# Modulation columns by four transposes and a sum instead of four small matmuls, and one weight piece moved ahead of a group's last columns

### What does this kernel compute?

```python
mod = (silu(c) @ w_ada + b_ada)            # row for the tokens, 6 * 2048
mod_c = silu(c_ctx) @ w_ada + b_ada        # row for the context
h = rms_norm(x, g_attn) * (1.0 + sc_a) + sh_a
hc = rms_norm(ctx, g_attn) * (1.0 + csc_a) + csh_a
pl, pc = h @ w_in, hc @ w_in               # 256 x 2048 by 2048 x 4928, each
```

### Which lines change?

`columns(c)` now makes four transposes (against the identity) of the 128 x 128 pieces of `rows_1` into all 512 columns of the bank. In the result, partition p of piece k holds the 128 values 32j + 16v + r of column 128k + p. `take(c)` reads those with r = 0 and adds up over j with one `tensor_reduce` into `s_col` or `b_col`, followed by a drain, and the instructions that were there then work in place from SBUF. The tile `pick` and its sum are gone, and the semaphore that it counted is counted by the instruction before it.

In PE's loop over groups 0 to 2, one early piece (the sixth, window 0, K-piece 1) now follows the last ada unit (u = 7), ahead of the columns of the odd chunk. Two pieces instead of three stand behind these columns.

```diff
@@ tiles
-        pick = at("row_pick", [P, 2], F32, 199.625)
@@ DVE, start
-            dve.scalar_tensor_tensor(g_one_b[:, :], small_cols[:, 2, :], 1.0, small_cols[:, 0, :], ALU.add, ALU.mult)
-            dve.tensor_reduce(pick[:, :], ident[:, :].rearrange("p (j v r) -> p v r j", j=4, v=2)[:, :, 0, :], AX.X, ALU.add).then_inc(sem("c_spread"), 1)
+            dve.scalar_tensor_tensor(g_one_b[:, :], small_cols[:, 2, :], 1.0, small_cols[:, 0, :], ALU.add, ALU.mult)\
+                .then_inc(sem("c_spread"), 1)
@@ DVE, take(c)
-                cols = ps[4 + c % 2][:, 0:8].rearrange("p (k v) -> p k v", v=2)
+                cols = ps[4 + c % 2][:, :].rearrange("p (k j v r) -> p k v r j", k=4, j=4, v=2)[:, :, :, 0, :]
+                dve.tensor_reduce((s_col if c % 2 == 0 else b_col)[:, k, :], cols, AX.X, ALU.add)
+                dve.drain()
                 if c % 2 == 0:
-                    dve.tensor_tensor(s_col[:, k, :], cols, spread2(small_cols[:, 0, k]), ALU.mult)
+                    dve.tensor_tensor(s_col[:, k, :], s_col[:, k, :], spread2(small_cols[:, 0, k]), ALU.mult)
...
                 else:
-                    dve.tensor_tensor(b_col[:, k, :], cols, spread2(small_cols[:, 1, k]), ALU.add)\
+                    dve.tensor_tensor(b_col[:, k, :], b_col[:, k, :], spread2(small_cols[:, 1, k]), ALU.add)\
                         .then_inc(sem("cols_taken"), 1)
@@ PE, columns(c)
                 for k in range(4):
-                    m = pe.matmul(ps[4 + c % 2][:, 2 * k:2 * k + 2], rows_1[:, c % 2, k * P:k * P + P], pick[:, :],
-                                  start=True, stop=True)
+                    m = pe.transpose(ps[4 + c % 2][:, k * P:k * P + P], rows_1[:, c % 2, k * P:k * P + P], ident[:, :])
@@ PE, loop over groups 0 to 2
                     ada_unit(c, q)
-                    if u < 5:
+                    if u < 5 or u == 7:
                         w, j = rest.pop(0)
                         early_piece(pe, w, g, j)
                     if q == 3:
                         columns(c)
```

### Where does the old version spend its time?

The page is one execution under the profiler, slowest core; times in us unless marked ns, Lnnn a source line. Parts: engine busy times, 40 slices in busy tenths (PEclk is TensorE's granted clock), DMA queues, the critical chain, the costliest instruction groups (busy, mean ns, idle before and its releaser), DMA issues.

```text
span 2786.5 us, 32875 instructions
## 1 busy us (share of the span) xinstructions
PE 2723.9 (98%) x12531; PEld 2213.9 (79%) x12531; DVE 1692.6 (61%) x2040; ACT 1161.9 (42%) x1520; POOL 201.4 (7%) x223
## 2 busy tenths in 40 slices
PE   5999999999999999999999999999999999999998
PEld 2687877688888888888888888888888888888887
DVE  2378974766566666655574566454555655656566
ACT  3222224544444444444454445444444444444444
POOL 0024404100100000000040000000000000000000
PEclk9999999999999999999999999999999999999999
DMA  9988873245656666555565544655565556556563
GB/s 350 347 279 308 307 282 114 76 176 202 237 198 240 242 245 238 193 191 186 180 212 196 171 152 169 203 196 196 172 206 187 190 181 195 186 191 190 188 194 121
DMA packets 285789, 577.35 MB, mean 207 GB/s; under 512 B 14019, under 2 KB 18595, under 8 KB 283647
## 3 DMA queue, kind: packets, MB, share of 16 engines
q1 hardware_dynamic: 276936, 542.05, 57.8%
q0 software_dynamic: 6752, 31.01, 3.1%
q10 hardware_dynamic: 2006, 3.02, 0.3%
HBM read 570.91 MB, written 5.14 MB: 207 GB/s over the span
## 4 chain that ended last, share of the span: by engine, by line
PE 85%; DVE 6%; DMA 5%; issue 1%; POOLq 1%; POOL 1%; DVEq 0%; ACT 0%; SPq 0%; ACTq 0%
PE bank L442 26%; PE bank L444 26%; PE bank L443 26%; DMA w_raw<-in_w_ada 5%; DVE proj_x L1759 2%; DVE w_lo L387 1%; DVE proj_ctx L1759 1%; PE bank L2147 1%; PE bank L725 1%; PE bank L1040 1%; PE bank L751 1%; PE bank L674 0%; PE bank L889 0%; PE bank L546 0%; PE bank L727 0%
## 5 line engine op out<-in xcount | busy, mean ns | idle before, releaser
L387 DVE TENSOR_TENSOR w_lo<-w_raw,w_hi 128x1024 fp32r<-128x1024 f32 (+1 forms) x848 | 1033.3, 1240 | 560.4 <-ACT w_hi L379 559.2
L379 ACT ACTIVATE w_hi<-w_raw 128x1024 fp32r<-128x1024 f32 (+1 forms) x848 | 879.7, 1053 | 1140.1 <-PE bank L444 972.8
L442 PE MATMUL bank<-w_hi,xa_hi 128*128 128x512 f32 (+1 forms) x2272 | 892.3, 393 | 12.0 <-DVE w_lo L387 12.0
L444 PE MATMUL bank<-w_hi,xa_lo 128*128 128x512 f32 (+1 forms) x2272 | 884.6, 389 | 0.0
L443 PE MATMUL bank<-w_lo,xa_hi 128*128 128x512 f32 (+1 forms) x2272 | 884.1, 389 | 0.0
L442 PEld LDWEIGHTS bank<-w_hi,xa_hi 128*128 128x128 f32 x2272 | 428.2, 188 | 112.2 <-issue 18.2
L444 PEld LDWEIGHTS bank<-w_hi,xa_lo 128*128 128x128 f32 x2272 | 427.9, 188 | 89.1
L443 PEld LDWEIGHTS bank<-w_lo,xa_hi 128*128 128x128 f32 x2272 | 428.2, 188 | 85.3
L442 PE MATMUL bank<-w_hi,ffn_act_hi 128*128 128x512 f32 x800 | 311.4, 389 | 0.0
L444 PE MATMUL bank<-w_hi,ffn_act_lo 128*128 128x512 f32 x800 | 311.3, 389 | 0.0
L443 PE MATMUL bank<-w_lo,ffn_act_hi 128*128 128x512 f32 x800 | 311.2, 389 | 0.0
(11 more groups left out here) (335 smaller groups left out, 1799.6 us busy)
## 6 DMA issues: line engine op xcount, KB each, us to landing
w_raw<-in_w_in SPq DMA_DIRECT2D x116, 1024.0 KB, 5.1
w_raw<-in_w_ada SPq DMA_DIRECT2D x80, 1024.0 KB, 7.2
w_raw<-in_w_up SPq DMA_DIRECT2D x64, 1024.0 KB, 5.7
w_raw<-in_w_down SPq DMA_DIRECT2D x64, 1024.0 KB, 5.0
w_raw<-in_ffn_wg SPq DMA_DIRECT2D x44, 1024.0 KB, 5.2
w_raw<-in_ffn_wu SPq DMA_DIRECT2D x44, 1024.0 KB, 5.2
w_raw<-in_ffn_wd SPq DMA_DIRECT2D x44, 1024.0 KB, 5.1
w_raw<-in_w_out SPq DMA_DIRECT2D x32, 1024.0 KB, 5.1
```

Of the source, the lines that this page charges most:

```text
L379: act.activation(w_part(0, slot, ks, w), raw[:, q, ks, 0:w], ACT.Copy)\
L387: dve.tensor_tensor(w_part(1, slot, ks, w), raw[:, q, ks, 0:w], w_part(0, slot, ks, w).bitcast(F32), ALU.subtract).then_inc(sem("lo_made"), 1)
L442: pe.matmul(out, xh, wh, start=first, stop=False)
L444: return pe.matmul(out, xl, wh, start=False, stop=last)
```

### How fast was the old version?

| what | value |
|---|---|
| median of 3 runs | 2790.02 us (2786.62 to 2790.3) |
| the profiled execution | 2788.28 us, span 2786.5 us |
| PE busy | 2723.9 us, 98% |
| DVE busy | 1692.6 us, 61% |
| ACT busy | 1161.9 us, 42% |
| mean granted clock of PE | 0.993 |
| moved by DMA | 577.35 MB, mean 207 GB/s |

### What happened to the run time?

The kernel needs nearly the same time, 0.15% more.

The changed kernel is slower, by about as much as the measurement can tell: median 2791.66 us against 2788.49 us (20 runs each), ratio 1.0015 with a 95% interval of 1.0009 to 1.0021, that is +4.2 us (+2.5 to +5.9); the medians alone lie 3.2 us apart. The profiled execution took 2787.98 us. It is the shortest of its twenty and the one with the highest mean granted clock (0.997; the others 0.993 to 0.996), and its span of 2786.2 us about equals the one of before (2786.5). So one profile against one profile shows no difference in the end; the stages show where it is.

A forecast was written before the change was run, and what follows sets the result against it. PE, busy 98%, bounds the kernel; in the front its work races freed slots and loads. Carried one to one, -0.1 - 1.9 + 1.9 + 0.7 = +0.6 us, named as 2790.6 us against the median; range 2785 to 2796.5.

The forecast's parts named there:

- one fall of the clock: Slower rival: half clock once at PE's new waits, +3 to +4 us; chance 0.25, including a fall behind each columns.
- The release: End of DVE's early_lo, which frees the raw slot that SP's next load waits for; take behind the mark 1.9 us later.
- interval 2: From 102.7 to 130.6 us: loads are already last, so the later take is paid in full, +1.9 us.
- the mark: Start of ScalarE's copy of rows 3, 5 or 7, behind an odd chunk's last ada unit: 71.6, 102.7, 130.6 us.
- Prices: Transposes save 0.4 us a time on the columns, DVE's new sum costs 0.3, the moved piece makes odd columns 2.0 later.
- the data path from release to the next mark: In interval 1: load issued at 82.4, 5.1 to land, 10.8 for four blocks, 1.0 for a unit: 99.3 us.
- interval 1: From 71.6 to 102.7 us: PE was last with 3.4 us of data slack; afterwards data is last at 29.2, -1.9 us.
- Interval 3: From 130.6 to 157.0 us: the second h_lo comes later and PE waits on it, 27.1 instead of 26.4, +0.7 us.
- Front: The stage up to the end of the last early piece at 157.0 us, forecast to end at 157.6.
- What I had carried one to one: Behind 157 us: all later loads and multiplications follow the last early piece, so the front's difference passes whole into the total.
- PE as the only bound: Faster rival in the front: loads have room, so PE's savings stand, -8.3 us, 2781.7; chance 0.05.
- Half clock at the new waits: Slower rival at PE's new idle waits: one event +3 to +4 us, chance 0.25; two up to +7.4, chance 0.11.

The follow-up runs named there:

- e1: Kernel before with only the sixth early piece moved ahead of the odd columns, no transposes or sum; +3.9 us (+1.1 to +6.4) against before.
- e2: Changed kernel with the piece put back behind the columns, so transposes and sum alone; -0.3 us (-2.8 to +2.2) against before.
- e6: Changed kernel with a second full early piece ahead of the odd columns; +15.9 us (+12.3 to +19.8) against before.
- e11: Kernel before with DVE making both early_lo right behind the tokens' modulation in groups 1 and 2; -0.8 us (-3.3 to +1.7) against before.
- e9: Changed kernel with the piece moved in group 2 only; +0.3 us (-2.2 to +2.5) against before.
- e10: Changed kernel with DVE making both early_lo right behind the tokens' modulation in groups 1 and 2; +0.8 us (-1.7 to +3.3) against before.
- e3: Changed kernel with only the sixth piece's first token tile ahead of the odd columns, the other three behind; -1.7 us (-4.2 to +0.6) against before.
- e7: Changed kernel with the piece moved in group 0 only; +1.1 us (-1.4 to +3.3) against before.
- e8: Changed kernel with one token tile ahead of the odd columns and both early_lo right behind the tokens' modulation in groups 1 and 2; 2780.72 us against 2785.83.

### Why was the prediction right, and where it was off?

**The place held, the size did not.** I forecast +0.6 us within 0.2% (5.6 us) and it was +4.2 (+2.5 to +5.9): within the range, but +0.6 itself lies outside the interval, and the number fell where I had put one fall of the clock (+3 to +4), without that fall in the profile. What decides is as stated: PE's savings became waits for loads, with `take` later by the moved piece. The release in interval 2 came 12.2 instead of 10.4 us behind the mark, 1.9 as worked out; e1, e2 and e6 show that the moved piece does it.

**Prices.** That 1.9 is met exactly is in part luck, since two terms were off by the same amount. The columns stood 2.2 us later behind the mark (2.88 instead of 0.65), not 2.0. Four transposes took 0.45 us in the chain (from 104.71), against 1.05 for the eight records behind a wait, so 0.6 and not 0.4 is saved. The transposes themselves save about what I took, 0.35 to 0.4: behind the same wait they took 0.66 in e2, and the eight records behind a piece took 0.80 in e1. The other 0.2 is what standing behind a wait costs either kind. The sum took 0.19 plus 0.08 to the next instruction (0.3 taken). The two chain rows, e2 and then e1:

```profile
102.63 0.66 PE bank L2156 x4
```

```profile
105.75 0.80 PE bank L2155 x8
```

The Trainium skill (TensorE: Matmul & The Clock Gate, Part 4) has about 390 ns for a transpose alone, of bf16, and about 275 ns in one kernel's context; the rows below show 272 ns for one record of fp32, which agrees with the second figure. The Trainium skill's rule, in the same part, that transposes do not count as busy for the clock gate in the same way is not borne out from 28 to 40 us, where they are 7.6 of 12 busy us at a clock of 1.00. The changed kernel's clock is 1.00 from 54 to 157 us with transposes at six places too, but at 0.45 us each among other matmuls these would hardly show it.

```profile
L2156 PE MATMUL bank<-identity,ada_rows x32: 270/272/329, 37.4 to 135.4; 128*128 128x128 f32 x32
...
L1732 DVE TENSOR_REDUCE shift_cols<-bank x4: 191/192/193, 44.4 to 135.7; 128x8 f32<-128x32 f32 x4
```

**The step that was mis-sized: the data path from release to the next mark.** I had "5.1 to land, four more blocks at 2.7, one unit 1.0", 16.9 us, and concluded 3.4 us of slack in interval 1 and a gain of 1.9. In the changed kernel the next mark follows the release by 18.2 us in both intervals (30.4 - 12.2, 30.5 - 12.2), in e2 by 18.4. So interval 1 was 30.4, not 29.2, and interval 2 was 30.5, not 29.9. Most of the missing time goes with a fetch of instructions, which the sum left out: the DMA engines that carry the loads also carry one packet of 16 KB every 18 to 30 us. The DMA view of 95 to 98.2 us in the changed kernel shows one; 2.2% of sixteen engines' 3.2 us is 1.1 us of one engine, by my estimate.

```profile
q1 hardware_dynamic: 607, 1.21, 102.4%
q8 instruction: 1, 0.02, 2.2%
```

e1 has both cases in one profile. Between its first release (84.6) and the next mark one such packet was fetched, at 93 to 94 us, and the path took 18.3 us; between its second release (115.2) and the mark none was, and it took 17.3. The last load of each interval in e1's chain, from issue to landing:

```profile
90.92 10.78 DMA w_raw<-in_w_ada
...
121.63 9.66 DMA w_raw<-in_w_ada
```

Both intervals of the changed kernel and of e2 have a packet there. This also accounts for e1's shorter interval 2 and e2's longer one. No run moved a packet by itself, so it stays a correlation.

**Interval 2 was misread.** I took the data to be last there in the kernel before, since my count reached 130.4 of 130.6. Its trace says that PE was: between 60 and 160 us PE waited for a load once, at 70.46 and never in interval 2, and e11, which released the slots 2.4 us earlier, left the interval at 27.9.

```profile
70.46 1.06 PE L2147 MATMUL bank<-w_raw,c_stationary 128*32 128x512 f32 x8 [0.80 <-DMA w_raw<-in_w_ada]
```

The two races were nearly level, so the later release was still paid, but not in full: without a packet interval 2 took 29.6 in e1, 1.6 more than before; the changed kernel's 2.5 is that and the packet. Whether the edit moved the packet there is open.

**Interval 3** was 27.4 against 27.1 counted (the terms add up to 27.0), with the forecast wait on L530 (waits of 1.2 and 0.4 us); e9 ties it to group 2's piece. **Front:** +2.7 us instead of +0.6: 1.2 from interval 1, 0.6 from interval 2, 0.3 from interval 3.

**What I had carried one to one.** From the start of L1876 (602.2 us; 602.0 after), all thirteen profiles need 2184.0 to 2184.4 us to the end. Everything that differs lies before. Between the front's end and there, two stages scatter whatever the kernel: 311 to 315 us up to L1864, then 129.3 or 131.0 according to whether the clock falls near 500 us. By stage, 450 to 520 us, kernel before and then changed:

```profile
450.00:520.00 70.00, 65.07 (x263) 40.14 (x262) 37.37 (x76) 31.98 (x75) 10.75 (x17) 0.95 0.16 44
```

```profile
450.00:520.00 70.00, 65.08 (x279) 40.56 (x278) 39.21 (x77) 32.96 (x77) 13.80 (x20) 1.00 0.19 52
```

The changed kernel's profile had the quick variant of the second stage (129.3 against 130.9) and 1.3 us less in the first, which hid its front. Front and total agree over the kernels to 2.6 us, but for e6, whose total rose 4 us more than its front; whether that is scatter of the stages between or more is open. The 1.5 us by which the changed kernel's total exceeds its front's +2.7 is within that.

**The rivals.** PE as the only bound is refuted by e6. Half clock at the new waits did not happen in the changed kernel's profile, where the longest wait was 1.7 us; it did at e6's waits of up to 3.9. The other nineteen runs had lower mean clocks and no trace, so for them it is open. My reason for the clock's fall at 73 us, the 0.7 us wait, did not hold up in e2. Up to its first mark e10 runs the changed kernel's instructions, and its clock was at half from about 70.5 to 74.5 us. So the full clock at 73 us, for which I counted 3.0 us on PE's side of interval 1, came true in this profile by luck in part: the piece does not secure it. The halves at 71.5 us (e3) and 100.6 us (e7) came to kernels of like order, and the profiles don't tell what sets them off.

### What carries over to other kernels?

Work that fills a short wait must be no longer than the wait if what waits has followers on another engine: a piece of 2.7 us in a gap of 0.7 us spared PE 0.7 and cost every load behind it 2.0. Before filling a gap, follow the released engine to the slot that it frees; there the order of its next instructions (free the buffer first, then what is not yet needed, but not so that the first user starves) was worth more than the gap. And when one profile of each kernel shows equal spans, compare stages up to the point where all traces agree, since a gain elsewhere by chance can hide a loss.

### What was not expected of the hardware?

The granted clock fell for some 3 to 7 us at different places of the same stage in kernels that differ by a few instructions: at 73 us in the kernel before, near 71 or 72 in e3, e8, e9 and e10, at 102 in e3, at 100.6 in e7, nowhere between 54 and 190 in the changed kernel and in e2 none from 56 to 189. Even the same instructions had it or not: up to the first mark and the columns behind it e11 runs what the kernel before runs, and stayed at 1.00 where the kernel before fell to 0.52. A fall near 500 us costs about 1.6 us: the stage between L1864 and L1876 took 130.9 to 131.1 us in the seven profiles that have one between 492 and 506 us, and 129.3 to 129.6 in the six that have none. That is more than a third of what this change moved.
